# Moving three fillers of an attention stage to other PSUM banks, one of them a step earlier

## The chip, the core and the metric

The program runs on one core of a Trainium2 chip. The metric is device time in microseconds (us) of one launch; 997.73 us is the median of three runs of the kernel before.

## What is computed

A decoder trunk of two layers on 256 tokens of width 1024, all in float32. Each layer normalises its input, projects it, and feeds three groups of heads: six sparse-attention heads (compressed, selected and window branches, gated), four mLSTM heads, and six latent-attention heads. Their outputs are concatenated, projected and added back; then a mixture of 32 experts with a top-2 choice follows. Cut to the parts that the change touches:

```python
hid  = silu(einsum('bnlshd,sldf->bnshf', blk, cmp_w1))   # compression of keys and values
comp = einsum('bnshf,sfd->bnshd', hid, cmp_w2)
k_cmp, v_cmp = rms_norm(comp[:, :, 0], k_norm_g), comp[:, :, 1]
pc  = masked_softmax(q @ k_cmp.T * scale + bias, mask)   # compressed branch
o_c = pc @ v_cmp
y_a = g0 * o_c + g1 * o_selected + g2 * o_window
y   = concatenate([rms_norm(y_a), y_b, rms_norm(y_c)])   # y_b: mLSTM, y_c: latent attention
x   = x + y @ w_out
```

## The kernel before

Each engine (PE = TensorE, ACT = ScalarE, DVE = VectorE, POOL = GpSimd, SP = the DMA queue) has a program of its own, written out by hand, with semaphores between them. PSUM is used as eight banks. Every use of a bank has a name in the list `BANK_USES`, and the order of that list is the order in which a bank changes hands: PE's `free(use)` waits until the use before it in the same bank has been evacuated, PE's `fill` marks the bank as filled, ACT or DVE call `full(use)` before they read it and count it as evacuated when they have read it. Instructions of an engine go in program order, so a wait on PE holds everything that PE has after it.

The stage that is changed runs once a layer, between the projections and the output projection. It works through nine attention groups g (0 to 2 latent attention, 3 to 5 selected, 6 to 8 window), each with two heads, as a software pipeline over 12 steps s. In step s PE does in this order: the logits of group s (L991) into banks 0 and 1 where s is even, or 2 and 3 where it is odd, the fillers of the step's first list, the transposes of the softmax weights of group s-2 into banks 4 and 5 (L1000 and L1005), the fillers of the second list, the product with the values of group s-3 into bank 6, called O0, O1, ... (L1017), and the fillers of the third list.

DVE's step: `kB` at the head of step 2 (L1921), `scores` of group s (L1881, then L1892), `between(s, 0)`, the copy of bank 5 (L1928), `between(s, 1)`, `weighted` of group s-3 (L1908 or L1913), `between(s, 2)`. ACT's step: `early(s)`, the copy of bank 4 (L1243, the line of its helper `evac`), the exponentials of group s (L1430), `between(s)`.

The fillers fit smaller work into that pipeline:

- `hid` (L896) is the hidden layer of the compression, in bank 6. DVE reads the bank last in L1778, and releases it with L1787 in step 1; L1794 then makes `hid_ready`.
- `qB` (L870, L876), `kB` (L876): transposes of queries and keys. `comp` (L917, L918): the compressed output, which waits for `hid_ready`.
- `yB` (L882): four transposes of the mLSTM output, read by ACT with two instructions of L1243.
- `kcT` (L924): compressed keys transposed, which waits for `ck_ready` (DVE L1809, step 3); DVE reads it with L1820. `clog` (L930): the logits of the compressed branch, read by DVE L1829. `cPT` (L936): its weights transposed.
- `cO0`, `cO1` (L943): the compressed output for the two halves of the tokens, read by DVE L1846.
- `yC0`, `yC1` (L882): six transposes of the latent-attention output; `yC1` is in bank 0, behind the logits of group 6. `wP..` (L961): part of the output projection.

Where no bank is named in `FILLER_BANK` a filler has bank 7, so before the change bank 7 passes through qA, qB, kB, comp, yB, kcT, clog, cPT, cO0, cO1, yC0 in that order, and bank 6 through hid, O0, O1 and so on.

Of the kernel before, what the change touches and what calls it, by code (L numbers as in the profile page):

```python
# [35 lines left out]
SEQ = 256  # L36
# [50 lines left out]
for _n, _w in C128:  # L87
# [7 lines left out]
LAG = 2  # L95
FILLERS = [[["hid"], ["qA"], []],
           [["qB"], [], []],
           [["kB"], ["comp"], []],
           [[], [], ["yB"]],
           [["kcT"], [], ["clog"]],  # L100
           [[], [], ["cPT"]],
           [["cO0"], ["cO1"], []],
# [3 lines left out]
           [["wP10"], [], []],  # L106
           [[], [], ["wP11"]]]
N_STEPS = N_GROUPS_ATT + LAG + 1
FILLER_BANK = {"hid": 6, "yC1": 0, "wP01": 2, "wP10": 3, "wP11": 0}
assert len(FILLERS) == N_STEPS  # L110


def group_uses():

    uses = []
    for s in range(N_STEPS):
        if s < N_GROUPS_ATT:
            uses += [(f"LA{s}", 2 * (s % 2)), (f"LB{s}", 2 * (s % 2) + 1)]
        uses += [(f, FILLER_BANK.get(f, 7)) for f in FILLERS[s][0]]
        if 0 <= s - LAG < N_GROUPS_ATT:  # L120
            uses += [(f"PA{s - LAG}", 4), (f"PB{s - LAG}", 5)]
        uses += [(f, FILLER_BANK.get(f, 7)) for f in FILLERS[s][1]]
        if s > LAG:
            uses += [(f"O{s - LAG - 1}", 6)]
        uses += [(f, FILLER_BANK.get(f, 7)) for f in FILLERS[s][2]]
    return uses
# [15 lines left out]
USE = {}  # L142
# [15 lines left out]
def trunk(nc, t, out):  # L158
    x_in, positions, rel_bias = t["x"], t["positions"], t["rel_bias"]
    ctx = ExitStack()  # L160
    with ctx:
        def sb(name, shape, dt=F32):
            return ctx.enter_context(nc.sbuf_tensor(name, shape, dt))
# [40 lines left out]
        gy = sb("gy", [P, KM])  # L204
# [18 lines left out]
        at = [0]  # L223

        def carve(*shape, parts=P, start=None):
            n = 1
            for s in shape:
                n *= s
            a = at[0] if start is None else start
            if start is None:  # L230
                at[0] = a + n
            v = arena[0:parts, a:a + n]
            if len(shape) == 1:
                return v
            names = "abcde"[:len(shape)]
            kw = {names[i]: shape[i] for i in range(len(shape))}
            return v.rearrange(f"p ({' '.join(names)}) -> p {' '.join(names)}", **kw)
# [22 lines left out]
        yT_b = [carve(SEQ, start=yT_at + i * SEQ) for i in range(3)] + [xT[:, 6, :], xT[:, 7, :]]  # L260
# [85 lines left out]
        evacuated = [Signal(f"bank{b}_evacuated", PER_BANK[b], credit=1) for b in range(8)]  # L346
# [96 lines left out]
        def is_filled(lay, use):  # L443
            b, k = USE[use]
            return filled[b].sem, filled[b].at(lay, k)
# [10 lines left out]
        def bank(use):  # L456
            return PS[:, USE[use][0], :]
# [771 lines left out]
        def _(act):  # L1229
# [11 lines left out]
            with act.Fori(0, DEPTH) as lay:  # L1241
                def evac(dst, src, use, last=True, **kw):
                    ins = act.activation(dst, src, ACT.Copy, **kw)  # L1243
                    if last:
                        ins.then_inc(evacuated[USE[use][0]].sem, 1)

                def full(use):
                    act.wait_ge(*is_filled(lay, use))
# [22 lines left out]
                def root(v, width, sig=None):  # L1271

                    step(act.activation(v, v, ACT.Ln, bias=eps_col[0:v.shape[0], :], scale=1.0 / width))
                    ins = act.activation(v, v, ACT.Exp, scale=-0.5)
                    if sig is not None:
                        ins.then_inc(sig.sem, 1)
# [10 lines left out]
                for i in (0, 1):  # L1287
                    full(f"xT{i}")
                    for k in range(2):
                        evac(xT[:, 2 * i + k, :], bank(f"xT{i}")[:, k * SEQ:(k + 1) * SEQ], f"xT{i}",  # L1290
                             last=(k == 1), scale=g1[:, 2 * i + k:2 * i + k + 1])
# [67 lines left out]
                for i in range(3):  # L1359
                    full(f"mq{i}")  # L1360
                    evac(mqT[:, 2 * i:2 * i + 2, :], bank(f"mq{i}")[0:QK, :].rearrange("p (k n) -> p k n", k=2), f"mq{i}",
                         scale=g_mqs[:, :])
# [13 lines left out]
                def early(s):  # L1376
                    if s == 1:
                        full("qA")
                        evac(qT[:, 0:2, :], bank("qA").rearrange("p (k n) -> p k n", k=2), "qA", scale=gqs[:, :])
                        act.wait_ge(hid_pre.sem, hid_pre.at(lay, 1))  # L1380
                        act.activation(hid_e, hid_b, ACT.Exp, scale=-1.0).then_inc(hid_exp.sem, 1)
                        full("qB")
                        evac(qT[:, 2, :], bank("qB")[:, 0:SEQ], "qB", last=False, scale=gqs[:, :])
                        evac(kT[:, 0, :], bank("qB")[:, SEQ:2 * SEQ], "qB", scale=gk[:, :])
                    if s == 7:
                        full("yC0")
                        for i in range(2, 4):
                            evac(yT_b[i], bank("yC0")[:, (i - 2) * SEQ:(i - 1) * SEQ], "yC0", last=(i == 3),
                                 scale=gy[:, 3 + i:4 + i])
                        full("yC1")  # L1390
                        evac(yT_b[4], bank("yC1")[:, 0:SEQ], "yC1", scale=gy[:, 7:8])

                def between(s):
                    if s == 2:
                        act.wait_ge(head_sums["cmp_k"].sem, head_sums["cmp_k"].at(lay, 1))
                        root(st[0:30, 4:5], HD, head_roots["cmp_k"])
                    if s == 3:
                        full("yB")
                        for i in range(2):
                            evac(yT_b[i], bank("yB")[:, i * SEQ:(i + 1) * SEQ], "yB", last=(i == 1), scale=gy[:, 3 + i:4 + i])  # L1400
                    if s == 4:
                        act.wait_ge(clog_pre.sem, clog_pre.at(lay, 1))
                        act.activation(clog[:, :, :, :], clog[:, :, :, :], ACT.Exp).then_inc(clog_exp.sem, 1)
                    if s == 5:
                        full("cPT")
                        evac(cPT, bank("cPT")[0:90, 0:SEQ], "cPT")
                        y_norm(1)

                def y_norm(i):

                    act.wait_ge(y_all.sem, y_all.at(lay, 2 - i))
                    for c in range(CH):
                        ins = square_sums(y_junk[:, i, c, :], y[:, c, i * (AW + BW):i * (AW + BW) + AW],
                                          st[:, 40 + 2 * i + c:41 + 2 * i + c])
                    step(ins)
                    root(st[:, 40 + 2 * i:42 + 2 * i], AW, sumsy)

                for g in range(N_GROUPS_ATT + LAG):
                    early(g)
                    if g >= LAG:  # L1420
                        full(f"PA{g - LAG}")
                        evac(PT[(g - LAG) % 2][:, 0:4, :], bank(f"PA{g - LAG}").rearrange("p (i n) -> p i n", i=4),
                             f"PA{g - LAG}")
                    if g < N_GROUPS_ATT:
                        act.wait_ge(p_pre.sem, p_pre.at(lay, g + 1))
                        for i in range(4):
                            c, k = i // 2, i % 2
                            a = k * P if c == 0 else 256 + k * SEQ
                            v = LP[g % 3][:, a:a + (c + 1) * P]
                            m = act.activation(v, v, ACT.Exp, bias=st[:, 160 + 4 * (g % 3) + i:161 + 4 * (g % 3) + i],  # L1430
                                               accum_out=st[:, 176 + 4 * g + i:177 + 4 * g + i])
                        m.then_inc(p_exp.sem, 1)
                    between(g)
# [10 lines left out]
                for i in (0, 1):  # L1444
                    full(f"nT{i}")
                    for k in range(2):
                        evac(xT[:, 2 * i + k, :], bank(f"nT{i}")[:, k * SEQ:(k + 1) * SEQ], f"nT{i}",
                             last=(k == 1), scale=g2[:, 2 * i + k:2 * i + k + 1])
# [84 lines left out]
        def _(dve):  # L1533
            n = [0]

            def link(ins):
                n[0] += 1
                ins.then_inc(vec_step, 1)
                dve.wait_ge(vec_step, n[0])
# [28 lines left out]
            def bc(ap, shape):  # L1568
                return ap.unsqueeze(len(ap.shape)).broadcast_to(shape)

            with dve.Fori(0, DEPTH) as lay:
# [3 lines left out]
                def full(use):  # L1575
                    dve.wait_ge(*is_filled(lay, use))
# [197 lines left out]
                def between(s, at):  # L1774
# [68 lines left out]
                    if s == 6 and at < 2:  # L1843

                        full(f"cO{at}")
                        link(dve.tensor_tensor(y[:, at, 0:AW].rearrange("p (h d) -> p h d", h=AH),  # L1846
                                               bank(f"cO{at}")[:, 0:AW].rearrange("p (h d) -> p h d", h=AH),
                                               bc(csum3[:, at, :], [P, AH, HD]), ALU.mult))
                        dve.sem_inc(evacuated[7].sem, 1)
                    if (s, at) == (6, 1):  # L1850
                        scale_y(1)
                    if (s, at) in ((8, 2), (9, 2), (10, 2)):
# [343 lines left out]
```

## Time and profile before

| | |
|---|---|
| Time, median of 3 runs | 997.73 us (997.03 to 999.11) |
| Profiled execution, its own time | 991.72 us |
| Profiled execution, span | 989.9 us |
| PE, ACT, DVE busy | 869.2, 266.7, 294.5 us |
| Mean granted TensorE clock | 0.967 |

The span goes from the first to the last instruction. All rows further down are of the profiled execution, whose own time lies 1.8 us over its span and 6.0 us under the median of the runs. The stage in question lies at about 110 to 175 us in the first layer and 584 to 651 us in the second. "Granted clock" is the share of full TensorE speed, 1.00 for 2.4 GHz and 0.50 for 1.2 GHz.

### The profile page before, as it was taken

The numbers are of one execution on the slowest core, as the hardware profiler recorded it, in microseconds if no ns is written. First come the engines' busy times: TensorE is split into PE (matmuls) and PEld (weight loads), VectorE is DVE, ScalarE is ACT, GpSimd is POOL, SyncE is SP. The second block draws the span as 40 slices with busy tenths as digits, with TensorE's granted clock in tenths as the row PEclk, the third lists the DMA queues.
The fourth block names the chain that finished last, engine by engine and source line by source line (L and its number), as shares of the span: only waits on it lengthen the run. The fifth ranks groups of instructions, "written<-read, shape, count | busy, mean of one in ns | idle before, by whom it ended". The sixth has DMA issues, their size and how long they took to land.

```text
span 989.9 us, 15097 instructions
## 1 busy us (share of the span) xinstructions
PE 869.2 (88%) x4958; PEld 506.1 (51%) x4958; DVE 294.5 (30%) x833; ACT 266.7 (27%) x702; POOL 75.8 (8%) x80
## 2 busy tenths in 40 slices
PE   4999989898998888886699998989899888888767
PEld 2754875564544444443374577657454443444333
DVE  2037864343111111112204776434411111111102
ACT  3133561212222222222203435321222222222110
POOL 0180000040000000000008000003100000000000
PEclk9999979999999999999799996998999999999899
DMA  8972300537999999997228230025499999999451
GB/s 248 314 220 85 129 1 1 205 136 269 362 422 421 423 421 422 423 374 250 88 85 244 85 127 2 1 112 228 166 349 417 422 423 420 422 422 421 182 215 42
DMA packets 64453, 247.48 MB, mean 250 GB/s; under 512 B 22537, under 2 KB 24809, under 8 KB 39060
## 3 DMA queue, kind: packets, MB, share of 16 engines
q1 hardware_dynamic: 63132, 242.45, 62.6%
q0 software_dynamic: 704, 2.77, 1.0%
q10 hardware_dynamic: 568, 1.65, 0.5%
q8 instruction: 26, 0.43, 0.2%
q14 instruction: 23, 0.19, 0.1%
HBM read 245.79 MB, written 2.63 MB: 251 GB/s over the span
## 4 chain that ended last, share of the span: by engine, by line
PE 62%; DMA 24%; DVE 6%; issue 3%; ACT 2%; SPq 1%; ACTq 0%; DVEq 0%
DMA ring<-in_moe_w_up 23%; PE PS L1091 14%; PE PS L727 11%; PE PS L1101 6%; PE PS L961 4%; PE PS L740 3%; PE PS L1223 3%; PE PS L1081 3%; PE PS L1017 2%; PE PS L1046 2%; PE PS L1107 2%; PE PS L991 1%; PE PS L704 1%; PE PS L714 1%; PE PS L1096 1%
## 5 line engine op out<-in xcount | busy, mean ns | idle before, releaser
L1091 PE MATMUL PS<-ring,arena 128*64 128x256 f32 x2048 | 263.8, 400 | 60.0 <-DMA ring<-in_moe_w_up 49.3
L1091 PEld LDWEIGHTS PS<-ring,arena 128*64 128x64 f32 x2048 | 139.8, 137 | 185.0 <-issue 61.2
L2087 DVE COPY arena<-PS 128x512 f32 x66 | 45.7, 692 | 299.4 <-PE PS L1107 299.4
L1101 PE MATMUL PS<-ring,arena 128*64 128x512 f32 x512 | 120.7, 593 | 1.8 <-ACT arena L1466 1.8
L727 PE MATMUL PS<-ring,arena 128*128 128x512 f32 (+2 forms) x320 | 112.5, 508 | 2.1 <-ACT arena L1243 2.1
L727 PEld LDWEIGHTS PS<-ring,arena 128*128 128x128 f32 x320 | 56.0, 190 | 52.7 <-issue 42.8
L1463 ACT ACTIVATE arena<-PS 128x128 f32<-128x128 f32 x66 | 18.3, 278 | 166.1 <-PE PS L1091 166.1
L1243 ACT ACTIVATE arena<-PS 128x512 f32<-128x512 f32 (+7 forms) x62 | 32.2, 531 | 106.8 <-PE PS L740 35.1
L1101 PEld LDWEIGHTS PS<-ring,arena 128*64 128x64 f32 x512 | 35.0, 135 | 50.7 <-issue 39.9
L1466 ACT ACTIVATE arena<-PS 128x128 f32<-128x128 f32 x66 | 18.3, 277 | 143.7 <-PE PS L1096 143.7
L2084 DVE TENSOR_TENSOR arena<-arena,PS 128x128 f32<-128x128 f32 x66 | 19.0, 287 | 119.1 <-ACT arena L1463 118.6
L1472 ACT ACTIVATE arena<-arena 128x512 f32 x62 | 39.3, 634 | 39.6 <-issue 37.0
L1475 ACT ACTIVATE arena<-PS 128x512 f32<-128x512 f32 x66 | 39.4, 598 | 31.7 <-PE PS L1101 29.2
L1107 PE MATMUL PS<-cst,arena 128*128 128x128 f32 x264 | 40.2, 275 | 6.9 <-ACT arena L1475 5.2
L1107 PEld LDWEIGHTS PS<-cst,arena 128*128 128x128 f32 x264 | 30.4, 140 | 13.0 <-ACT arena L1475 9.5
L961 PE MATMUL PS<-ring,arena 128*128 128x512 f32 x80 | 36.2, 599 | 0.0
L659 POOL TENSOR_SCALAR arena<-arena,cols 128x256 f32<-128x256 f32 x32 | 31.0, 970 | 48.2 <-DVE arena L1601 44.9
L740 PE MATMUL PS<-arena,ring 128*128 128x256 f32 x128 | 32.3, 419 | 2.3 <-DVE arena L1593 2.3
L1430 ACT ACTIVATE arena<-arena,st 128x128 f32<-128x128 f32 (+1 forms) x72 | 31.8, 443 | 7.4 <-DVE st L1892 7.3
L740 PEld LDWEIGHTS PS<-arena,ring 128*128 128x128 f32 x128 | 27.2, 214 | 7.4 <-issue 3.1
L704 PE MATMUL PS<-cst 128*128 128x256 f32 x116 | 30.7, 423 | 0.0
L1017 PE MATMUL PS<-arena 128*128 128x64 f32 x216 | 29.4, 291 | 1.2 <-DVE arena L1913 1.2
(313 smaller groups left out, 881.9 us busy)
## 6 DMA issues: line engine op xcount, KB each, us to landing
ring<-in_moe_w_gate SPq DMA_DIRECT2D x64, 1024.0 KB, 12.4
ring<-in_moe_w_up SPq DMA_DIRECT2D x64, 1024.0 KB, 14.5
ring<-in_moe_w_down SPq DMA_DIRECT2D x64, 1024.0 KB, 10.8
ring<-in_w_in SPq DMA_DIRECT2D x6, 2048.0 KB, 10.4
ring<-in_w_out SPq DMA_DIRECT2D x4, 2048.0 KB, 8.6
ring<-in_w_in SPq DMA_DIRECT2D x2, 2632.0 KB, 9.7
ring<-in_w_in SPq DMA_DIRECT2D x2, 1440.0 KB, 11.3
ring<-in_nsa_cmp_w SPq DMA_DIRECT2D x4, 512.0 KB, 12.5
```

What stands on the lines that cost most here:

```text
L704: pe.matmul(PS[:, b, at0:at0 + 256], ident, const("causal"), start=True, stop=True)
L727: ins = pe.matmul(bank(use)[:, at0:at0 + b - a], xT[:, m, c * P:(c + 1) * P], w[:, m, a - o:b - o], start=(m == 0), stop=(m == KM - 1))
L740: ins = pe.matmul(bank(use)[:, k * SEQ:(k + 1) * SEQ], w_in_view(0)[:, m, (2 * i + k) * P:(2 * i + k + 1) * P], xT[:, m, :], start=(m == 0 ...
L961: m = pe.matmul(bank(use), yT_b[i][:, c * P:(c + 1) * P], w_out_view(half)[:, 3 + i, :], start=(i == 0), stop=(i == 4))
L1017: m = pe.matmul(o, PT[g % 2][:, i, :], values(g, k, s), start=(s == 0), stop=(s == c))
L1091: ins = pe.matmul(PS[k * WIN:(k + 1) * WIN, u % 3, 0:FE], xw[u % 3][:, m, :], w[:, :, m, k:FE:2], start=(m == 0), stop=(m == KM - 1))
L1101: ins = pe.matmul(PS[k * WIN:(k + 1) * WIN, 4 + u % 3, :], hT[:, f, :], w[:, f, k * 512:(k + 1) * 512], start=(f == 0), stop=(f == 1))
L1107: ins = pe.transpose(PS[:, 7, j * P:(j + 1) * P], yw[u % 3][:, j * P:(j + 1) * P], ident)
L1243: ins = act.activation(dst, src, ACT.Copy, **kw)
L1472: act.activation(xw[u % 3], xs[:, :, bass.ds(o, WIN)], ACT.Copy).then_inc(xw_ready.sem, 1)
L1475: return act.activation(yw[u % 3], PS[:, 4 + u % 3, :], ACT.Copy)
L2087: return dve.tensor_copy(ysT[:, :, bass.ds(o, WIN)].rearrange("p (k j) n -> p k j n", k=2), PS[:, 7, :].rearrange("p (j k n) -> p k j n", ...
```

## The change

`kB` moves from bank 7 to bank 6, behind `hid`. `yB` moves from the third list of step 3 to the third list of step 2, and from bank 7 to bank 6, behind `kB` and ahead of O0. `cO1` moves from bank 7 to bank 2, behind the logits of group 5 and ahead of those of group 7. ACT's reading of `yB` moves from `between(3)` (behind the exponentials of group 3) to `early(3)` (ahead of the copy of bank 4 in step 3). DVE's release of `cO0` and `cO1` goes to the bank that each has. No operation is added or left out.

```diff
 FILLERS = [[["hid"], ["qA"], []],
            [["qB"], [], []],
-           [["kB"], ["comp"], []],
-           [[], [], ["yB"]],
+           [["kB"], ["comp"], ["yB"]],
+           [[], [], []],
            [["kcT"], [], ["clog"]],
            [[], [], ["cPT"]],
            [["cO0"], ["cO1"], []],
...
-FILLER_BANK = {"hid": 6, "yC1": 0, "wP01": 2, "wP10": 3, "wP11": 0}
+FILLER_BANK = {"hid": 6, "kB": 6, "yB": 6, "cO1": 2, "yC1": 0, "wP01": 2, "wP10": 3, "wP11": 0}
...
                         evac(kT[:, 0, :], bank("qB")[:, SEQ:2 * SEQ], "qB", scale=gk[:, :])
+                    if s == 3:
+                        full("yB")
+                        for i in range(2):
+                            evac(yT_b[i], bank("yB")[:, i * SEQ:(i + 1) * SEQ], "yB", last=(i == 1), scale=gy[:, 3 + i:4 + i])
                     if s == 7:
...
-                    if s == 3:
-                        full("yB")
-                        for i in range(2):
-                            evac(yT_b[i], bank("yB")[:, i * SEQ:(i + 1) * SEQ], "yB", last=(i == 1), scale=gy[:, 3 + i:4 + i])
...
-                        dve.sem_inc(evacuated[7].sem, 1)
+                        dve.sem_inc(evacuated[USE[f"cO{at}"][0]].sem, 1)
```

## Rows read from the trace of the kernel before

**Rows 1.** Page of the profile: span, and the chain that ended last by engine.

```profile
span 989.9 us, 15097 instructions
...
PE 62%; DMA 24%; DVE 6%; issue 3%; ACT 2%; SPq 1%; ACTq 0%; DVEq 0%
```

**Rows 2.** PE in order of time, layer 0: start, length, line, count, idle before.

```profile
118.27 0.38 PE L876 MATMUL PS<-cst,arena 128*128 128x128 f32 x2
...
120.09 0.27 PE L917 MATMUL PS<-w_cmp,arena 64*30 64x64 f32 x2 [0.78 <-DVE arena L1921]
...
122.01 1.45 PE L1017 MATMUL PS<-arena 128*128 128x64 f32 x12
123.30 0.61 PE L882 MATMUL PS<-cst,arena 128*128 128x128 f32 x4
123.83 0.93 PE L991 MATMUL PS<-arena 64*128 64x128 f32 x8
127.46 0.30 PE L924 MATMUL PS<-cst,arena 30*64 30x30 f32 x4 [2.71 <-ACT arena L1243]
...
141.03 0.91 PE L943 MATMUL PS<-arena 90*128 90x384 f32 x2 [1.16 <-DVEq L1849]
...
143.16 1.51 PE L991 MATMUL PS<-arena 64*128 64x128 f32 x8
```

**Rows 3.** DVE in order of time, layer 0.

```profile
118.38 0.17 DVE L1787 TENSOR_SCALAR arena<-arena 128x30 f32<-128x30 f32 x1
...
119.18 0.25 DVE L1794 TENSOR_TENSOR arena<-arena 64x90 f32<-64x90 f32 x1
119.46 0.48 DVE L1921 TENSOR_SCALAR arena<-PS,gk 128x256 f32<-128x256 f32 x1
...
124.61 0.24 DVE L1809 TENSOR_SCALAR arena<-arena,st 30x64 f32<-30x64 f32 x1
...
128.28 0.48 DVE L1820 TENSOR_SCALAR arena<-PS,gk 64x15 f32<-64x15 f32 x2
...
141.99 0.56 DVE L1846 TENSOR_TENSOR arena<-PS,st 128x384 f32<-128x384 f32 x1
```

**Rows 4.** ACT in order of time, layer 0.

```profile
123.36 0.20 ACT L1274 ACTIVATE st<-st 30x1 f32<-30x1 f32 x1
...
126.51 0.81 ACT L1243 ACTIVATE arena<-PS,gy 128x256 f32<-128x256 f32 x2
```

**Rows 5.** Chain that ended last, in order of time, layer 0.

```profile
127.46 0.30 PE PS L924 x4
...
129.89 2.51 PE PS L930 x12
...
149.31 4.49 PE PS L961 x10
```

**Rows 6.** The same chain, layer 1.

```profile
601.54 0.42 PE PS L924 x4
...
603.43 2.45 PE PS L1017 x12
605.89 2.50 PE PS L930 x12
...
624.89 4.49 PE PS L961 x10
```

**Rows 7.** Windows of 1 us: length, PE busy, granted clock, DMA share, GB/s.

```profile
129.00:130.00 1.00, 1.00 (x10) 0.85 0.00 0
...
136.00:137.00 1.00, 1.00 (x8) 0.74 0.02 8
...
600.00:601.00 1.00, 0.00 (x0) 0.87 0.00 0
...
617.00:618.00 1.00, 1.00 (x6) 0.60 0.00 0
```

**Rows 8.** DMA issues in order of time, layer 0.

```profile
184.50 0.33 SPq L543 DMA_DIRECT2D ring<-in_moe_w_gate  x1
```

## The prediction, made before the changed kernel was built or run

> **What bounds the kernel now.** The profile's page comes first: TensorE (PE) alone makes up 62% of the chain that ended last, and DMA 24% [rows 1]. The chain in order of time then shows where. Through the attention groups it runs on PE, with short stretches on ScalarE (ACT) and VectorE (DVE), and it leaves them for the weight loads of the experts, which are issued only when PE has got there: the second expert's first load goes out at 184.50, long after the stage [rows 8]. So what PE gains between step 2 and the end of the stage should reach the end one for one, and no load is close enough to hide or to take it.
>
> PE's instructions in order of time then show three holes in layer 0: 0.78 us ahead of comp (L917), 2.71 us ahead of kcT (L924) and 1.16 us ahead of cO1 (L943) [rows 2]. The largest ends on ACT's L1243, which ends at 126.51 + 0.81 = 127.32 [rows 4]: that is the evacuation of yB in step 3, put behind the exponentials of group 3. kcT has bank 7 behind yB, though its own input, ck, was ready at 124.61 + 0.24 = 124.85 [rows 3]. In layer 1 kcT starts at 601.54 against 127.46, 474.08 later [rows 5, 6], with the same pattern. Last I read the granted clock: it falls to 0.50 at about 129.85 in layer 0 and comes back at about 136.5; in layer 1 it falls at about 600.9 and comes back at about 617.4 [rows 7]. Both falls follow the large hole.
>
> **Step 2: kB and comp.** kB now needs hid freed, by DVE's L1787 (118.38 + 0.17 = 118.55), where it was issued at 118.27 [rows 2, 3]: 0.3 to 0.4 us later, inside the hole of 0.78. comp no longer waits for kB's evacuation (L1921, to 119.94) but for hid_ready (L1794, to 119.43) and starts some 0.5 us sooner [rows 3]. That brings nothing, as DVE, which reads comp after `scores`, is busy until then. yB, issued next, waits for L1921 as comp did, so it starts at 120.09. Its four transposes take 123.83 - 123.30 = 0.53 [rows 2]. logits(3) and the transposes behind it end about 0.2 us later, so PE reaches O0 at about 122.15 instead of 122.01.
>
> **Step 3: the stall moves to O0.** Bank 6 now passes from yB to O0. ACT can read yB only once its step 2 is done, at 123.36 + 0.20; two evacuations of 0.81 together, begun as the next instruction in line, end at 124.28, and with 0.14 from ACT's end to PE's start (127.32 to 127.46) O0 starts at 124.42 [rows 2, 4]. PE is idle from 122.15 to 124.42, 2.3 us. Queued behind O0 are logits(4), kcT, the transposes of group 2's weights, O1 and clog. O0 costs 1.29 (122.01 to 123.30), logits(4) 0.9 [rows 2]: kcT could start at 126.6, and ck has been ready since 124.85, so nothing more holds it. From kcT to clog took 129.89 - 127.46 = 2.43 [rows 5], which gives clog at 129.0. The check from the other side: clog also needs kcT read by DVE, L1820, 128.28 + 0.48 = 128.76 [rows 3], plus 0.15. DVE is not late there as long as logits(4) is done by about 126.7. So clog starts at 129.0 instead of 129.89: **0.9 us a layer**. ACT's exponentials of group 3 start under 0.1 us later, as DVE's maxima, not ACT, set them; bounds for that are 0 and 0.81, and it would be read by PE only in step 5.
>
> In layer 1 the clock had fallen before kcT. O0 and logits(4) would now be over at 126.6 + 474.08 = 600.7, just at the fall, and kcT to clog takes 605.89 - 601.54 = 4.35 at half clock [rows 6]: clog at 605.0, again 0.9 sooner. What follows, clog itself (2.51 at full clock or 2.50 at half [rows 5, 6]), logits(5), transposes and O2, are PE's own and move with it.
>
> The Trainium skill ("TensorE: Matmul & The Clock Gate", section "Step-by-step: what each phase is for") says that matmuls stay in program order and only weight loads are pulled ahead. This speaks against the change, since a waiting O0 then holds the ready logits(4); by it the gain is the 0.9 above, and if later matmuls could pass, kcT would be bound by ck alone and the gain nearer 2.5.
>
> **Step 6: cO1.** In bank 2 it finds the bank free (group 5 was read long before) and doesn't wait for cO0's evacuation. The hole of 1.16 goes, but a new wait comes: logits(7) has bank 2 behind cO1 and so waits for DVE's second L1846. That ran from 141.99 to 142.55 [rows 3], held until then by `scores(6)`, cO0 and the copy of bank 5, which don't move for this part of the change. logits(7) could start at 142.7 instead of 143.16 [rows 2]: **0.5 us in layer 0**. Bounds are 0 (if DVE's second L1846 comes later) and 1.16. In layer 1, at half clock, PE is behind DVE there and had no such hole: 0.
>
> **Sum.** 0.9 + 0.9 + 0.5 = 2.3 us. The profiled execution's own time, 991.72 (span 989.9), would be 989.4. It lies 6.0 us under the median of the runs, a difference that I can't place; taken as unchanged, the forecast is 997.73 - 2.3 = **995.4 us**, with 994.2 to 996.8 as this case's own range (each term within a half or so). About 0.2%, 2.0 us, is what a measurement of this kernel can tell from no change, so even this case lies near the line.
>
> **Rival A: the clock stays up.** PE's idle time in steps 2 and 3 shrinks by about 0.5 us a layer and is followed by denser work. If the clock doesn't fall, PE's stretch from clog to the first L961 (129.89 to 149.31, 605.89 to 624.89 [rows 5, 6]) loses its slow part. Of the 6.7 us of low clock in layer 0, clog's 2.5 cost the same either way, so the other 4.2 give back 2.1; in layer 1, of 16.5, less clog and the hole, 13 give back up to 6.5, of which DVE's and ACT's work, by comparison with layer 0's, lets perhaps 4 through. Sum 2.3 + 2.1 + 4 = 8.4: 989.3 us; 993.3 if only layer 0 is spared. For it: low clock costs more than any hole here. Against: in layer 1, if the hole is 2.7 us as in layer 0 and ends at 601.54, the clock fell after about 2.0 us of it, and 2.3 remain. Chance 0.2.
>
> **Rival B, slower: the clock falls sooner.** The hole now ends at 124.42 with O0 and logits(4) still ahead of kcT. If the clock is at half from O0 on, O0 takes 2.45 [rows 6], logits(4) 1.7, and kcT to clog 4.35: clog at 124.42 + 8.5 = 132.9 against 129.89 in layer 0 (3.0 later) and against 605.89 - 474.08 = 131.8 in layer 1 (1.1 later). Less 0.5 for cO1 this is +3.6: 1001.3 us. It decides from the point at which the fall comes before about 128 in layer 0 (each us of full-clock work becomes two: 129.0 + 0.9). In the trace of before the fall came 2.4 us after the hole's end in layer 0 and 0.7 before it in layer 1, so by the same distance both layers are near or past that point; but a fall that comes sooner may also end sooner, ahead of logits(5) and O2, which gives most of it back. Chance 0.14.
>
> The Trainium skill (the same page, section "What's actually happening") says that the throttled state is the default and that activity releases it. This fits either rival and prices neither.
>
> **Rival C: nothing is gained.** logits(4) now starts at 125.7, and `scores(4)` on DVE started at 126.95 by its own queue; a margin of under 0.3 us. If O0 leaves 0.3 us later than I work out, DVE, kcT's reading and clog slide along, and at 0.9 later all is gone. The same if ACT reads yB behind something I overlooked. 997.0 to 998.0, say 997.6. For it: three engines are within half a us of each other here. Chance 0.18.
>
> The forecast's case keeps 0.48. Its half above 2.0 us and a little more, 0.29, and rival A's 0.2 make faster 0.49; its rest and rival C make same 0.37; rival B slower 0.14. The range leaves out the far ends of A and B: 991.0 to 999.2.
>
> **What would show it.** In the changed profile, layer 0: L882 x4 right behind comp near 120.1; an idle time of 2.2 to 2.4 us ahead of an L1017, ended by ACT L1243, in place of the one ahead of L924; clog (L930) at 129.0; no idle time ahead of the second L943 and one of about 0.6 ahead of the next L991, ended by DVE L1846; the same in layer 1 but for the last. Wrong: a hole at O0 over 2.7 us, a clock that falls ahead of O0, or clog at 129.9 or later. I would be wrong in the whole if stages after the attention groups gave the time back, which no row here speaks for.

## The result and the profile after

The changed kernel takes 979.34 us in the median of six runs (976.42 to 982.71), against 997.38 us of six runs of the kernel before (984.94 to 1003.28): a ratio of 0.9841, 95% interval 0.9805 to 0.9878. That is 18 us, where 2.3 were forecast, and outside the range. Here and in the table further down, ratios leave out the slow runs (over 1.5% above the fastest run of the same kernel), while medians are over all runs. The profiled execution took 979.84 us against 991.72. The page of the profile after: the span, the granted clock in 40 slices in tenths (9 is 0.9 or more), and the chain that ended last.

```profile
span 978.0 us, 15011 instructions
...
PEclk9999999999999999998899997999999999999999
...
PE 59%; DMA 25%; DVE 7%; issue 3%; ACT 3%; SPq 2%; ACTq 0%; DVEq 0%
```

The share of PE in that chain went from 62% to 59% [rows 1]. PE in order of time in layer 0, the rows that answer to [rows 2]; the layer's stage now begins 1.77 us earlier (its first L727 with 146 columns starts at 104.70 instead of 106.47), which has to be added when two times are compared:

```profile
116.73 0.44 PE L876 MATMUL PS<-cst,arena 128*128 128x128 f32 x2
...
117.79 0.27 PE L917 MATMUL PS<-w_cmp,arena 64*30 64x64 f32 x2
...
118.28 0.66 PE L882 MATMUL PS<-cst,arena 128*128 128x128 f32 x4
...
122.47 1.55 PE L1017 MATMUL PS<-arena 128*128 128x64 f32 x12 [1.86 <-ACT arena L1243]
123.95 1.35 PE L991 MATMUL PS<-arena 64*128 64x128 f32 x8
125.23 0.42 PE L924 MATMUL PS<-cst,arena 30*64 30x30 f32 x4
...
128.59 1.48 PE L930 MATMUL PS<-arena 128*128 128x30 f32 x12
...
135.13 0.88 PE L943 MATMUL PS<-arena 90*128 90x384 f32 x2 [1.04 <-ACT arena L1243]
...
136.51 0.81 PE L943 MATMUL PS<-arena 90*128 90x384 f32 x2
...
138.53 0.93 PE L991 MATMUL PS<-arena 64*128 64x128 f32 x8
```

The order is the forecast one. comp (117.79) and yB (118.28) stand together, the hole ahead of kcT (L924) is gone, and O0 (L1017) waits 1.86 us for ACT's L1243 in its place. The second L943, cO1, has lost its wait, and in this layer logits(7) (L991 at 138.53) follows without the new one that was forecast. The wait of 1.04 us ahead of the first L943, cO0, isn't in [rows 2], where PE came there later; it isn't made by the change, as before_spin_fit below has it with the old order (1.05). ACT, against [rows 4], reads yB right behind its root:

```profile
121.48 0.20 ACT L1274 ACTIVATE st<-st 30x1 f32<-30x1 f32 x1
121.59 0.82 ACT L1243 ACTIVATE arena<-PS,gy 128x256 f32<-128x256 f32 x2
```

In layer 1 the wait at O0 is 1.87 us, and there the L991 at 611.71, logits(7), waits for DVE's release of cO1, in the layer for which none was forecast:

```profile
593.14 1.55 PE L1017 MATMUL PS<-arena 128*128 128x64 f32 x12 [1.87 <-ACT arena L1243]
...
599.69 2.71 PE L930 MATMUL PS<-arena 128*128 128x30 f32 x12
...
611.71 0.93 PE L991 MATMUL PS<-arena 64*128 64x128 f32 x8 [0.31 <-DVEq L1849]
```

But kcT at 125.23 has 0.42 us, as in layer 1 of before. In layer 0 clog starts 23.89 us into the stage (128.59 - 104.70), where before it was 23.22 (129.69 - 106.47, from PE's rows): 0.67 later, and not 0.9 sooner as forecast. In layer 1 it is 24.31 against 25.08, 0.77 sooner. And clog lasts 1.48 us in layer 0, not 2.5. Windows of 1 us of the changed kernel (length, PE busy, granted clock, DMA share, GB/s), first of layer 0 and then of layer 1, against [rows 7], tell why:

```profile
124.00:125.00 1.00, 1.00 (x9) 0.66 0.00 0
...
127.00:128.00 1.00, 1.00 (x8) 0.64 0.00 0
```

```profile
595.00:596.00 1.00, 1.00 (x11) 0.67 0.00 0
...
605.00:606.00 1.00, 1.00 (x9) 0.71 0.08 16
```

The clock fell in both layers behind the hole at O0, but it was low for 3.4 us in layer 0 and 10.2 us in layer 1. Before, it was low for 6.8 us in layer 0 (129.7 to 136.6) and 17.1 in layer 1 (600.7 to 617.8), and in layer 0 it fell once more, 2.3 us after the end of the hole ahead of cO1 (141.03), for 3.4 us (143.4 to 146.8), which the prediction overlooked. Bank6_only further down has that hole in both layers (1.12 and 1.11 us) without such a fall, so the one doesn't always follow from the other. Windows of before:

```profile
143.00:144.00 1.00, 1.00 (x9) 0.67 0.00 0
144.00:145.00 1.00, 1.00 (x6) 0.50 0.00 0
...
146.00:147.00 1.00, 1.00 (x7) 0.62 0.00 0
```

Two last differences lie outside the stage. The part from the router's matmuls (L1062) to the gathering of the tokens (L1081) in layer 1 took 2.7 us less, at a granted clock of 1.00 against 0.80. The head of layer 0 (from the first L714 to the stage) took 89.4 us against 91.3, and here the clock was 1.00 in both. It is a matter of the execution and not of the change: cO1_only, with kB and yB as before, took 89.4, and after_again, with the changed kernel, 92.6. What makes the head vary isn't shown.

### The profile page after: what moved, and what is told of

Its sections match the earlier page's. It is cut to its first block, busy times and chain, and to the rows that moved or that the text cites. A ratio compares the mean times of both kernels' runs of the same rounds, so it can differ in the third digit from the quotient of the medians.

```text
span 978.0 us, 15011 instructions
## 1 busy us (share of the span) xinstructions
PE 858.8 (88%) x4958; PEld 496.4 (51%) x4958; DVE 293.8 (30%) x833; ACT 266.1 (27%) x702; POOL 76.2 (8%) x80
## 3 DMA queue, kind: packets, MB, share of 16 engines
q10 hardware_dynamic: 568, 1.65, 0.5%
## 4 chain that ended last, share of the span: by engine, by line
PE 59%; DMA 25%; DVE 7%; issue 3%; ACT 3%; SPq 2%; ACTq 0%; DVEq 0%
DMA ring<-in_moe_w_up 25%; PE PS L1091 14%; PE PS L727 11%; PE PS L1101 6%; PE PS L961 4%; PE PS L740 3%; PE PS L1081 3%; PE PS L1223 3%; PE PS L1017 2%; PE PS L1046 2%; PE PS L1107 1%; PE PS L991 1%; PE PS L714 1%; PE PS L1096 1%; SPq L543 1%
## 5 line engine op out<-in xcount | busy, mean ns | idle before, releaser
L727 PE MATMUL PS<-ring,arena 128*128 128x512 f32 (+2 forms) x320 | 112.5, 508 | 2.1 <-ACT arena L1243 2.1
L727 PEld LDWEIGHTS PS<-ring,arena 128*128 128x128 f32 x320 | 56.0, 189 | 52.7 <-issue 42.8
L1243 ACT ACTIVATE arena<-PS 128x512 f32<-128x512 f32 (+7 forms) x62 | 32.2, 530 | 100.8 <-PE PS L740 33.0
L961 PE MATMUL PS<-ring,arena 128*128 128x512 f32 x80 | 36.2, 599 | 0.0
L1017 PE MATMUL PS<-arena 128*128 128x64 f32 x216 | 28.3, 284 | 4.9 <-ACT arena L1243 3.7
L740 PE MATMUL PS<-arena,ring 128*128 128x256 f32 x128 | 30.3, 400 | 2.4 <-DVE arena L1593 2.4
L1017 PEld LDWEIGHTS PS<-arena 128*128 128x128 f32 x216 | 27.7, 204 | 6.2 <-ACT arena L1243 4.2
L1223 PE MATMUL PS<-arena 128*128 128x512 f32 x64 | 27.9, 594 | 1.7 <-DVE arena L2130 1.7
## 6 DMA issues: line engine op xcount, KB each, us to landing
ring<-in_w_in SPq DMA_DIRECT2D x2, 2632.0 KB, 10.2
```

What stands on the lines that cost most here:

```text
L727: ins = pe.matmul(bank(use)[:, at0:at0 + b - a], xT[:, m, c * P:(c + 1) * P], w[:, m, a - o:b - o], start=(m == 0), stop=(m == KM - 1))
L740: ins = pe.matmul(bank(use)[:, k * SEQ:(k + 1) * SEQ], w_in_view(0)[:, m, (2 * i + k) * P:(2 * i + k + 1) * P], xT[:, m, :], start=(m == 0 ...
L961: m = pe.matmul(bank(use), yT_b[i][:, c * P:(c + 1) * P], w_out_view(half)[:, 3 + i, :], start=(i == 0), stop=(i == 4))
L1017: m = pe.matmul(o, PT[g % 2][:, i, :], values(g, k, s), start=(s == 0), stop=(s == c))
L1223: m = pe.matmul(bank(use), cwT[:, s, c * P:(c + 1) * P], ys[:, s, half * 512:(half + 1) * 512], start=(s == 0), stop=(s == 3))
```

## Experiments

All ran five rounds against the kernel before, in four series, each with one chip for its kernels and for its runs of before; so ratios, and not medians, are compared between series. "Stage" is the time from the first L727 with 146 columns to the first L961, for layers 0 and 1 of the one profiled execution.

| kernel | median us | ratio (95% interval) | stage us | granted clock in it |
|---|---|---|---|---|
| before, first profile | 997.38 | 1 | 42.8, 44.2 | 0.88, 0.81 |
| before_again | 995.44 | 1.0009 (0.9971 to 1.0047) | 48.9, 48.9 | 0.72, 0.72 |
| changed kernel | 979.34 | 0.9841 (0.9805 to 0.9878) | 38.3, 41.0 | 0.96, 0.88 |
| after_again | 979.48 | 0.9861 (0.9801 to 0.9921) | 36.8, 36.8 | 1.00, 1.00 |
| bank6_only | 985.7 | 0.9886 (0.9836 to 0.9936) | 41.9, 41.9 | 0.88, 0.88 |
| cO1_only | 995.01 | 0.9940 (0.9890 to 0.9989) | 44.1, 44.1 | 0.81, 0.81 |
| before_spin | 981.69 | 0.9867 (0.9835 to 0.9899) | 39.0, 39.0 | 1.00, 1.00 |
| before_spin_fit | 983.56 | 0.9860 (0.9818 to 0.9901) | 38.1, 38.2 | 1.00, 1.00 |
| before_spin_two | 985.02 | 0.9908 (0.9866 to 0.9949) | 38.1, 42.7 | 1.00, 0.88 |
| after_spin | 975.15 | 0.9810 (0.9775 to 0.9845) | 37.5, 37.5 | 1.00, 1.00 |
| after_spin_fit | 979.53 | 0.9831 (0.9789 to 0.9872) | 36.8, 36.8 | 1.00, 1.00 |
| after_spin_step3 | 979.02 | 0.9858 (0.9822 to 0.9893) | 36.8, 36.8 | 1.00, 1.00 |
| after_spin_step6 | 978.66 | 0.9866 (0.9828 to 0.9904) | 38.3, 38.3 | 0.96, 0.96 |
| after_read_early | 983.88 | 0.9901 (0.9869 to 0.9933) | 45.3, 37.8 | 0.77, 0.95 |
| after_read_early_spin6 | 987.05 | 0.9910 (0.9870 to 0.9949) | 41.7, 38.6 | 0.88, 0.96 |
| after_read_early_spin_all | 977.02 | 0.9792 (0.9754 to 0.9830) | 36.8, 36.8 | 1.00, 1.00 |
| after_read_late | 993.84 | 0.9949 (0.9917 to 0.9982) | 49.2, 42.5 | 0.76, 0.92 |

**Is it real, and which part is it?** The changed kernel and the kernel before once more, and each part alone.

> The changed kernel once more, as the yardstick of this series. Theory 1 (the stage of the attention groups gives the time: its shorter hole in step 3 and the missing hole in step 6 shorten it by some 2 us of structure, and the time at half clock that follows the holes shrinks with them): 0.980 to 0.990 of before, with 4.4 and 3.3 us less in the two stages, and the rest of the gain made of half-clock time elsewhere that varies from execution to execution. Theory 2 (the gain is mostly of the executions shown so far, in which before met more low clock outside the stage): nearer 0.99 to 1.00.

> The kernel before, unchanged, as a null of this series and for a second profile of it. Both theories: 1.000 of before, within its own spread. The profile tells which differences outside the stage of the attention groups repeat: theory 1 has low clock in this stage every time (12% and 19% of it lost in the first profile) and elsewhere by chance; theory 2 has the low clock of the router stage (spins at L704) in before and not in the changed kernel every time.

```diff
# bank6_only, against the changed kernel
-FILLER_BANK = {"hid": 6, "kB": 6, "yB": 6, "cO1": 2, "yC1": 0, ...
+FILLER_BANK = {"hid": 6, "kB": 6, "yB": 6, "yC1": 0, ...
# cO1_only, against the kernel before (with the release of its own bank)
-FILLER_BANK = {"hid": 6, "yC1": 0, ...
+FILLER_BANK = {"hid": 6, "cO1": 2, "yC1": 0, ...
```

> kB and yB moved as in the change, cO1 left in bank 7 behind cO0. Theory 1: most of the gain is here, kcT no longer waits; 0.983 to 0.992 of before, 0.5 to 1.5 us slower than the changed kernel, with the hole ahead of the second L943 back. Rival (the missing hole in step 6 is what keeps the clock up): within 0.3% of before.

> Only cO1 moved to bank 2; kB and yB as before. Theory 1: 0.5 us a layer at most, 0.998 to 1.000 of before, with kcT's hole of 2.7 us and the clock's fall behind it unchanged. Rival (the missing hole in step 6 is what keeps the clock up): over half of the whole gain, below 0.993.

The gain repeats (0.9861), and the kernel before against itself shows no difference (1.0009). The bank 6 part alone gives 1.1%, in the range that was expected; the hole ahead of the second L943 is back (1.12 us in layer 0), but the distance to the changed kernel, 6.2 us by the medians, is more than the 0.5 to 1.5 that were expected. The ratio of cO1_only, 0.9940, lies outside the expected 0.998 to 1.000. It rests on six of its twelve runs, and the medians over all runs, 995.01 against 995.41, show no gain, so one by this part alone isn't settled.

The second profile of before is the finding. Its stage took 48.9 us in both layers, 4.7 to 6.1 more than in the first profile. Windows over the two stages:

```profile
106.65:155.55 48.90, 45.45 (x310) 0.72 0.17 66
587.93:636.83 48.90, 45.47 (x311) 0.72 0.17 66
```

and two of its PE rows. The hole ahead of kcT is nearly the same, 2.66 us. The clock fell at 126.7, inside the hole, and stayed at half to 154.0, though PE was busy all the while from 127.62 on.

```profile
127.62 0.42 PE L924 MATMUL PS<-cst,arena 30*64 30x30 f32 x4 [2.66 <-ACT arena L1243]
...
131.76 2.71 PE L930 MATMUL PS<-arena 128*128 128x30 f32 x12
```

The router part of layer 1, which had low clock in the first profile, has none here, so the expectation's second theory (low clock there every time) is out. after_again has the opposite of before_again: no low clock in either stage.

```profile
107.90:144.69 36.79, 33.78 (x311) 1.00 0.22 87
572.65:609.42 36.77, 33.78 (x311) 1.00 0.22 87
```

```profile
130.24 1.52 PE L930 MATMUL PS<-arena 128*128 128x30 f32 x12
...
136.83 0.88 PE L943 MATMUL PS<-arena 90*128 90x384 f32 x2 [1.04 <-ACT arena L1243]
...
138.20 0.81 PE L943 MATMUL PS<-arena 90*128 90x384 f32 x2
```

Clog (L930) is 1.52 us there and 2.71 in before_again. Outside the two stages the low clock, summed over windows of 2 us, is 37.5 and 38.8 us in the two profiles of before and 27.7 and 38.1 in those of the changed kernel; inside them it is 27.3 and 54.6 against 13.6 and 0. The runs say the same without a profile: over 70 runs of the kernel before in these series the time falls by 7.6 us for each 0.01 of mean granted clock (correlation -0.94; mean 0.961, 995.7 us). The six runs of the changed kernel have a median clock of 0.979. By that line 0.018 of clock are worth 13.7 us, and before would take 982.0 us at 0.979; the changed kernel takes 979.3, so an estimate of 2.7 us is left for what the change does at equal clock. None of the 70 runs reaches 0.979 (the highest is 0.973), but before_spin_fit and before_spin_two below, with the old order at a median clock of about 0.977, lie on the same line within 0.1 us in the mean.

**Is it the clock alone?** Throwaway matmuls in the hole keep PE at work there and leave the old order as it is. The helper `spin(bank, column, n)` issues n matmuls of constants, 256 columns each, whose result nobody reads; a row of L704 counts each of them twice.

```diff
# before_spin, in PE's loop over the steps (8; _fit: 5; _two: 2)
+if s == 4:
+    free("LA5")
+    spin(2, 0, 8)
 for use in FILLERS[s][0]:
     filler(use)
```

> The kernel before, with eight throwaway matmuls of 256 columns (some 2.4 us) in bank 2 in step 4, between logits(4) and kcT: they fill the hole of 2.7 us and change nothing that any engine reads. Clock theory (the change gains most of its time because the clock falls less and returns sooner): the stage shrinks from 43 to 49 us to 38 to 41, the whole is 0.985 to 0.990 of before, though every wait is still there. Rival (the order of waits itself gives the time, and low clock is hidden behind VectorE and ScalarE): the clock stays up and the whole is within 0.4% of before.

> As before_spin (0.987 of before), but five throwaway matmuls in place of eight, about 2.3 us in a hole of 2.7. Clock theory: clock up, some 1 us a layer less than before_spin, 0.984 to 0.987. If a hole of 0.4 us and the hole of step 6 let the clock fall: 0.988 to 0.994.

Both are met: 0.9867 and 0.9860, about as far as the changed kernel came, with the old banks and the old order. The eight ran for 3.72 us and not 2.4, beyond the hole, so in before_spin kcT came 0.87 us later than in before_spin_fit. In before_spin_fit the five take 2.43 us, the wait for ACT is still there behind them (0.35), and kcT isn't delayed by them. (The lines behind the edit have numbers higher by 3: L1246 and L1852 are L1243 and L1849 of before.)

```profile
124.69 2.43 PE L704 MATMUL PS<-cst 128*128 128x256 f32 x10
127.47 0.30 PE L924 MATMUL PS<-cst,arena 30*64 30x30 f32 x4 [0.35 <-ACT arena L1246]
...
129.70 1.47 PE L930 MATMUL PS<-arena 128*128 128x30 f32 x12
...
136.25 0.88 PE L943 MATMUL PS<-arena 90*128 90x384 f32 x2 [1.05 <-ACT arena L1246]
...
138.04 0.91 PE L943 MATMUL PS<-arena 90*128 90x384 f32 x2 [0.25 <-DVEq L1852]
```

```profile
106.50:144.63 38.13, 35.69 (x321) 1.00 0.21 84
577.28:615.46 38.18, 35.75 (x320) 1.00 0.21 84
```

The clock was at 1.00 in all four stages. So the low clock was most of the price, and the wait itself little: at full clock the stage of before lasts 38.13 us, that of after_again 36.79. The difference, **1.34 us a layer, is what banks and order give**. Clog starts 23.20 us into the stage here (129.70 - 106.50) and 22.34 in after_again (130.24 - 107.90): 0.86 of it comes from steps 2 to 4, 0.48 from later ones. Nearly all of the 0.48 lies at cO1: from the first to the second L943 it is 1.79 us (136.25 to 138.04) against 1.37 (136.83 to 138.20).

```diff
# after_spin (6 and 3; _fit: 4 and 2; _step3: only the 4; _step6: only the 2)
+if s == 3: free("LA4"); spin(0, 0, 6)     # ahead of O0
+if s == 6: free("cO1"); spin(2, 0, 3)     # ahead of cO0
```

> The changed kernel with throwaway matmuls in what is left of its holes: six ahead of O0 in step 3 (bank 0), three ahead of cO0 in step 6 (bank 2). Clock theory: the clock never falls in the stage, which takes 36.8 us in both layers each time, and the whole is 1 to 3 us below the changed kernel with less spread (0.979 to 0.984 of before). Rival: within 0.3% of the changed kernel, or above it by what the throwaway matmuls delay.

> As after_spin (0.981 of before), but with four and two throwaway matmuls in place of six and three, which ran some 0.9 and 0.5 us beyond their holes (2.75 us for six, 1.56 us for three). Clock theory: the clock stays up as before, and each layer is up to 1 us shorter: 0.979 to 0.981 of before. Rival (fewer of them don't keep the clock up): 0.983 to 0.987, as the changed kernel.

The stage was at full clock in both. After_spin's ratio is as expected, but its stage took 37.46 us and not 36.8, as its six and three matmuls (2.75 and 1.56 us) ran beyond their holes; after_spin_fit has the 36.79. Its ratio, 0.9831, misses the expected 0.979 to 0.981 and lies in the range of the rival, whose cause, a clock that falls in the stage, its profile doesn't show. The intervals of 0.9810 and 0.9831 overlap; the median granted clock of the runs was 0.989 and 0.977, so the low clock outside the stage differed. Against the changed kernel, 0.9841 and 0.9861, a gain is likely and not settled.

**Is it the length of the hole?**

```diff
# after_read_early: ACT reads yB in step 2 instead of step 3
-if s == 3: full("yB"); ...                                   # in early(s)
+if g == 2: full("yB"); ...                                   # behind the copy of bank 4
# after_read_late: behind the exponentials of group 3, in between(s)
# after_read_early_spin6: read early, and spin(2, 0, 3) ahead of cO0
# after_read_early_spin_all: spin(2, 0, 1) ahead of kcT, O1 and clog, spin(2, 0, 2) ahead of cO0
```

> The changed kernel, but ScalarE reads yB in step 2, behind the copy of bank 4 and ahead of the exponentials of group 2, not in step 3. No throwaway work. O0 then has its bank about 2.2 us sooner: the hole of 1.86 us ahead of it shrinks to 0.3, the clock doesn't fall, the stage takes 35 to 36.8 us. The exponentials of group 2 start 0.4 us later. Clock theory: 0.978 to 0.983 of before. Rival (VectorE sets the pace of steps 2 to 4): the hole moves on to kcT or the weights of group 1, and it is within 0.3% of the changed kernel.

> As after_read_early, with three throwaway matmuls ahead of cO0 in step 6. If the hole of 1.04 us in step 6 matters for the clock: another 0.5 to 2 us less than after_read_early. If not: the same as that within 0.2%.

The reading did what it was for: O0 no longer waits, and the holes of steps 3 and 4 are 0.47, 0.67 and 0.46 us, together less than the one of 1.86. The expectation failed all the same, at 0.9901. In layer 0 the clock fell at 128.3, in the middle of clog, and stayed low to 148.8; in layer 1 it fell too, for 3.4 us (stages of layers 0 and 1 below):

```profile
123.56 0.30 PE L924 MATMUL PS<-cst,arena 30*64 30x30 f32 x4 [0.47 <-DVE arena L1809]
...
125.34 1.55 PE L1017 MATMUL PS<-arena 128*128 128x64 f32 x12 [0.67 <-DVE arena L1908]
127.34 1.92 PE L930 MATMUL PS<-arena 128*128 128x30 f32 x12 [0.46 <-DVE arena L1820]
129.20 1.66 PE L991 MATMUL PS<-arena 64*128 64x128 f32 x8
```

```profile
105.05:150.35 45.30, 43.61 (x310) 0.77 0.18 71
582.65:620.48 37.83, 35.71 (x311) 0.95 0.22 85
```

The throwaway work in step 6 brought nothing that shows (0.9910).

> As after_read_early (0.990 of before, with three holes of 0.47, 0.67 and 0.46 us and a clock that fell behind them), with one throwaway matmul in each of these three holes and two ahead of cO0. Clock theory: the clock stays up, the stage takes 35.5 to 36.8 us, 0.977 to 0.981 of before, the best of all. Rival (the early reading itself costs, by the later exponentials of group 2): 0.986 or more.

Met: 0.9792 is the lowest ratio of all, with five throwaway matmuls a layer and the clock at 1.00. Its interval overlaps those of after_spin and after_spin_fit, and its stage of 36.8 us is that of after_spin_fit, so the early reading itself gave nothing there. The first of them, 0.70 us, stands right ahead of kcT, which no longer waits:

```profile
122.64 0.70 PE L704 MATMUL PS<-cst 128*128 128x256 f32 x2
123.27 0.30 PE L924 MATMUL PS<-cst,arena 30*64 30x30 f32 x4
```

> The changed kernel, but ScalarE reads yB behind the exponentials of group 3, where it stood before the change. O0 then waits for it: the hole ahead of O0 grows from 1.86 to some 4 us, and everything of step 3 and 4 on TensorE is late. If the length of the hole is what the clock answers to, and the order alone gives nothing: slower than before, 1.002 to 1.010, with a stage of 45 to 51 us. If the banks alone gave the gain: 0.986 to 0.992.

Missed on the other side. The hole ahead of O0 is 4.89 us,

```profile
125.39 2.82 PE L1017 MATMUL PS<-arena 128*128 128x64 f32 x12 [4.89 <-ACT arena L1243]
```

and the kernel still isn't slower than before: 0.9949 from nine of its twelve runs, with medians over all runs of 993.84 against 995.67. The range for the banks alone, 0.986 to 0.992, wasn't met either. Its stage took 49.2 us in layer 0 and 42.5 in layer 1, so here too the low clock's length varied widely.

> The kernel before with two throwaway matmuls (about 1 us) between logits(4) and kcT: all waits as before, but the hole there is about 1.8 us, as long as the one that the changed kernel has ahead of O0. If the length of the hole decides: the clock behaves as in the changed kernel, 0.986 to 0.991 of before, a stage of 38 to 42 us. If its place in the order of work decides: 0.996 to 1.000, a stage of 43 to 49 us.

With two throwaway matmuls ahead of kcT the old hole is 1.65 us in layer 0 and 1.60 in layer 1, near the changed kernel's 1.86, in its old place:

```profile
123.02 1.13 PE L704 MATMUL PS<-cst 128*128 128x256 f32 x4
125.79 0.30 PE L924 MATMUL PS<-cst,arena 30*64 30x30 f32 x4 [1.65 <-ACT arena L1246]
```

The ratio is 0.9908, two thirds of before_spin's gain or somewhat less: the clock stayed up in layer 0 and fell in layer 1. So a shorter hole matters by itself, and more than half of the gain can be had without the new order. But the two matmuls both shorten the hole and are work for PE, and this run can't part the two. The interval (from 0.9866) overlaps the changed kernel's, so how much the place of the hole adds isn't settled.

> The changed kernel with the hole ahead of O0 filled by four throwaway matmuls; the one of 1.04 us ahead of cO0 stays. If the hole of step 3 is what lets the clock fall in the changed kernel: as after_spin_fit, 0.979 to 0.983, the clock at 1.00 through the stage. If step 6 matters too: 0.984 to 0.987.

> The changed kernel with only the hole ahead of cO0 filled, by two throwaway matmuls; the hole of 1.86 us ahead of O0 stays. If the hole of step 3 is what lets the clock fall: as the changed kernel, 0.984 to 0.988, with low clock behind O0 in some executions. If step 6 alone matters: 0.979 to 0.983.

The profiles tell the holes apart: with step 3's hole filled the clock is at 1.00 in both layers, with only step 6's filled it falls in both (0.96). The times don't: 0.9858 and 0.9866 are the changed kernel's, and 0.9858 lies in the range that was expected if step 6 mattered too. What low clock the changed kernel has left in this stage costs too little to be read from the whole.

## Why the prediction was wrong

**What bounds the kernel, the moves through the queues, and step 2** were right: the chain went on through the same engines, comp and yB stand where they were put, and no later stage took the gain back.

**The stall moves to O0** was right in place and releaser, 1.86 us instead of 2.3. O0 started at 122.47 + 1.77 = 124.24 on the old axis, forecast 124.42. (The forecast's addends for ACT give 124.37 and not 124.28, but the row of 121.59 shows that L1243 starts before the root's 0.20 us are over, so the smaller figure was the better one.) Clog at full clock came 0.86 us sooner than in before_spin_fit, forecast 0.9. In the first profile of the changed kernel it did not: in layer 0 it came 0.67 later, one of the prediction's own signs of being wrong, because the clock had fallen ahead of it.

**cO1** was right in half. The old wait is gone, and the 0.48 us found at full clock agree with its 0.5, though by some luck: it was forecast for layer 0 only, where it came in both, and the wait that it removes is then only 0.25 us (the row at 138.04) and not 1.16. The new wait at logits(7) didn't come in layer 0, where it was forecast, but in layer 1 (0.31 us). The prediction had PE reach logits(7) too early, as it reckoned without the wait for ACT ahead of cO0 (1.04 us). Banks and order in all, forecast at 2.3 us for both layers, measured 2.7 by the stages and 2.7 by the line through the clocks.

**The sum failed**, by a term that it put at nothing. It took the clock as unchanged, and gave the case where it isn't to a rival with a chance of 0.2. The clock was worth some 13.7 of the 18 us by the line, and by the stages (before 42.8, 44.2, 48.9, 48.9, mean 46.2; changed 38.3, 41.0, 36.8, 36.8, mean 38.2) 16 us for two layers, of which 2.7 are banks and order. The means are of two executions each, so the split is an estimate; that low clock behind the hole was the price is shown by before_spin_fit.

**Rival A** named the mechanism and was undersized, 8.4 us in all. Some of its terms were misread. Clog was taken as 2.5 us at either clock, because [rows 5, 6] show 2.51 and 2.50; but layer 0's ran from 129.89, just when the clock had fallen [rows 7], so both were rows at half clock. At full clock it is 1.5. The second fall of the clock in layer 0, 3.4 us from 143.4 on, is missing. And the low clock of 6.7 and 16.5 us (6.8 and 17.1 by the windows) was taken for the kernel's, when it was one execution's: before_again had 27 us in each layer. The hint was in the table and in the prediction: an execution 6.0 us faster than the median of its runs, "a difference that I can't place". It was a lucky one for the clock.

**Rival B**, that the clock falls sooner and this makes it slower, was right in its first half. The clock did fall sooner, ahead of clog in both layers, 1.9 and 2.2 us after the hole's end, and in layer 0 clog was late by it. But it came back after 3.4 and 10.2 us, sooner than before, which gave back more than was lost; the prediction had named this way out. **Rival C** did not come: the slack on DVE held.

The Trainium skill ("TensorE: Matmul & The Clock Gate", section "What's actually happening") says that the throttled state is the default and that activity releases it. By that rule throwaway matmuls in a hole should pay; the runs agree (0.9867 with eight of them). But before_again shows a limit of it: 26.4 us of busy PE did not bring the clock back. The same page, section "A second HAM failure mode: psum-queue depth-cycling", says of a kernel of bf16 matmuls with 512 columns that frequent small idle times of PE between groups of matmuls made the clock swing. after_read_early, with holes of 0.47, 0.67 and 0.46 us, agrees: its clock fell behind them, once in each layer.

**What stays open** is what makes the low clock end: 3.4 us in layer 0 of one execution of the changed kernel, 27 in one of the kernel before, with PE busy but for the first microsecond, and 4.89 us of idle time in after_read_late without the loss that I expected. So the runs show that the change leaves less low clock, but not why the changed kernel's hole is followed by less of it than the old one. With the holes of steps 3 and 4 filled it never fell in this stage, in six kernels and twelve stages.

## What to carry to other kernels

In this kernel a wait of TensorE had two prices: the time that it holds up the work behind it, and that work at half clock. What the change saved of the first was 1.3 us a layer, and of the second an estimated 7. Before a sum is made, look at several executions: when the runs of one kernel spread by 1.9% and follow the mean granted clock, a single profile is a draw, and a row's duration is only known together with the clock in its window. To learn what a hole costs through the clock, fill it with throwaway matmuls, few enough that they end before the wait does, and leave the order alone. That is also a cheap repair (0.986 with five of them a layer; 0.979 with five spread over other holes, the new banks and the early reading). It is no cure everywhere: the kernel before already has such matmuls around the router's L1062, and its clock was at 0.80 there in layer 1 of the first profile.

## What the runs showed of the hardware that was not expected

Low clock lasted through 26.4 us of PE without an idle time (before_again, 127.62 to 154.0, and as long in layer 1), in work made of matmuls of 64, 30 and 128 columns with a weight load for each. The mean granted clock of a run, from 0.949 to 0.973 for the kernel before, goes with most of its spread in time (correlation -0.94). A throwaway matmul of 256 columns took 0.46 to 0.49 us at full clock (2.43 for five in before_spin_fit, 2.75 for six in after_spin), and 0.70 us when it stood alone.
